# Two mixers of a two-block transformer stack: the second mixer's end reordered by token halves with head norms from per-token sums, and the score products of two 16-head attentions made over 128 rows

### Which function is being tuned?

```python
rel = jax.nn.relu(jnp.einsum('bthd,bsd->bths', iqb, ik) * idx_scale)     # 8 indexer heads of 64
score = jnp.einsum('bths,bth->bts', rel, iwb)
score = jnp.where(causal[None], score, -jnp.inf)
_, sel = lax.top_k(score, topk)                                          # 64 of up to 256 keys
...
o = o * lax.rsqrt(jnp.mean(o * o, axis=-1, keepdims=True) + EPS) * norm_g.reshape(D_HEADS, D_VAL)
return o.reshape(B_, S_, D_HEADS * D_VAL) * jax.nn.silu(gate)
```

### What was edited?

The second mixer's end: the index scores of half 0 are made over its 128 keys alone; the scores of half 1 come one block later, their relus go into eight places of their own (the free `hg_QL1`, `hg_KL1`), and DVE finishes half 0 before it begins half 1. The sums of squares are taken per token: eight products with one column of ones, so that 128x8 sums stand with the tokens on the partitions; root and reciprocal are made of those eight columns, spread along a diagonal (`hg_f`), and turned back to all partitions by two products of ones with 512 columns (`ho_root`). Norm gain and gate are multiplied in within the second round of half 1. High and low parts are made in two instructions of 512 columns each. PE no longer waits for `hg_y` before `spin`, which has 10 turns as in the other attentions.

The two 16-head attentions: queries are used as whole 128-row chunks, and the keys are stored twice the size with zeros in the other head's half (`ml_kB`, `sw_k`); rows 96 to 127 of `ml_q` and `ml_k` are zeroed. POOL writes the zeros, ahead of its loads of tables; the copies of keys are split in two by halves (`copy_halves` on ACT, two products on DVE for `swa_in` 8).

```diff
 (order of groups)
     scores(0)
-    odd_in(2, 3)
+    odd_in(2)
     scores(1)
-    odd_in(4)
     for h in range(4):
         g(("ho", h), "act")
-    odd_in(5)
-    for h in range(4):
-        g(("ho_sq", h), "act")
+    odd_in(3)
+    g(("ho_sq",), "act")
+    odd_in(4, 5)
+    for half in range(2):
+        g(("ho_root", half), "dve")
     odd_in(6, 7)
 (POOL)
             added(pool, "peer1")
+            pool.memset(ml_kB[64:128, 0], 0.0).then_inc(zero_rows, 1)
+            pool.memset(ml_kB[0:64, 1], 0.0).then_inc(zero_rows, 1)
+            pool.wait_ge(zero_rows, 1)
+            pool.memset(ml_q[96:128], 0.0).then_inc(zero_rows, 1)
+            pool.wait_ge(zero_rows, 3)
+            pool.memset(ml_k[96:128], 0.0).then_inc(zero_rows, 1)
             pool.dma_start(ml_neg, c_neg).then_inc(ml_in, 16)
...
             added(pool, "ffn0")
+            pool.memset(sw_k[64:128, 0], 0.0).then_inc(zero_rows, 1)
+            pool.memset(sw_k[0:64, 1], 0.0).then_inc(zero_rows, 1)
             pool.dma_start(sw_bias, c_swa).then_inc(sw_in, 16)
+            pool.wait_ge(zero_rows, 6)
 (PE)
                     if i == ATT_LAG_PT:
-                        if kind == "dsa":
-                            pe.wait_ge(hg_y, 3)
-                        spin(16 if kind == "dsa" else 10)
+                        spin(10)
...
-                    pe.matmul(ps[:, 0:T], od_iq[r, hd // 2, tt * P:(tt + 1) * P], od_ik[r, :],
+                    span = (tt + 1) * P
+                    pe.matmul(ps[:, 0:span], od_iq[r, hd // 2, tt * P:(tt + 1) * P], od_ik[r, 0:span],
...
-            lin("odd_in", [5], hn)
+            lin("odd_in", [3], hn)
+            ps = bank(("ho_sq",))
+            pe.wait_ge(ho_sq_s, 1)
             for hd in range(4):
-                norm(("ho_sq", hd), [sq[:, hd, :]], ho_sq_s, hd)
+                for tt in range(NT):
+                    last = pe.matmul(ps[:, hd * NT + tt:hd * NT + tt + 1], sq[:, hd, tt * P:(tt + 1) * P], ones[:, 0:1],
+                                     start=True, stop=True)
+            last.then_inc(group_done, 1)
+            lin("odd_in", [4, 5], hn)
+            pe.wait_ge(ho_spread, 1)
+            for half in range(2):
+                pe.matmul(bank(("ho_root", half))[:, :], ones, hg_f[:, half * 512:(half + 1) * 512],
+                          start=True, stop=True).then_inc(group_done, 1)
             lin("odd_in", [6, 7], hn)
...
-            attention("mla", lambda hd: [ml_q[0:96, hd, :]] if hd < 8 else [half_rows(ml_qB, (hd - 8) // 2, hd % 2)],
-                      lambda hd: [ml_k[0:96, hd, :]] if hd < 8 else [half_rows(ml_kB, (hd - 8) // 2, hd % 2)],
+            pe.wait_ge(zero_rows, 4)
+            attention("mla", lambda hd: [ml_q[:, hd, :]] if hd < 8 else [ml_qB[:, (hd - 8) // 2, :]],
+                      lambda hd: [ml_k[:, hd, :]] if hd < 8 else [ml_kB[:, hd % 2, (hd - 8) // 2, :]],
...
-            attention("swa", lambda hd: [half_rows(sw_q, hd % 8, hd // 8)],
-                      lambda hd: [sw_k[64 * (hd // 8):64 * (hd // 8) + 64, :]],
+            pe.wait_ge(zero_rows, 6)
+            attention("swa", lambda hd: [sw_q[:, hd % 8, :]], lambda hd: [sw_k[:, hd // 8, :]],
 (ACT)
+            def copy_halves(key, dst):
+
+                ps = take(key)
+                act.activation(dst[0:64, 0], ps[0:64, 0:T], ACT.Copy)
+                act.activation(dst[64:128, 1], ps[64:128, 0:T], ACT.Copy).then_inc(read_by["act"], 1)
...
-            for hd in range(4):
-                act.activation(sq[:, hd, :], hg_o[:, hd, :], ACT.Square).then_inc(ho_sq_s, 1)
-            odd_in(5)
-            for hd in range(4):
-                root(("ho_sq", hd), 128, sq[:, 4 + hd, :])
-            odd_in(6, 7)
-            for hd in range(4):
-                high(od_yH[:, 4 + hd, :], hg_o[:, hd, :])
+            act.activation(sq[:, 0:4, :], hg_o, ACT.Square).then_inc(ho_sq_s, 1)
+            odd_in(3)
+            root(("ho_sq",), 128, small[:, 48:56], 8)
+            odd_in(4, 5, 6, 7)
+            for half in range(2):
+                high(od_yH[:, 4 + 2 * half:6 + 2 * half, :], hg_o[:, 2 * half:2 * half + 2, :],
+                     ("ho_root", half))
 (DVE; the loops over both halves side by side, with the four head norms behind them, are replaced by)
+            def outputs_by_root():
+
+                read_of(dve, ("ho_sq",))
+                link(dve.reciprocal(small[:, 48:56], small[:, 48:56]))
+                dve.tensor_tensor(hg_f.rearrange("p (a b) -> p a b", a=8), spread(ident, 1, 8),
+                                  spread(small[:, 48:56], 2, P), ALU.mult).then_inc(ho_spread, 1)
+                dve.wait_ge(silu_s, 1)
+                for hd in range(4):
+                    last = dve.scalar_tensor_tensor(hg_o[:, hd, :], hg_o[:, hd, :], V("odd_hg_norm", hd),
+                                                    od_hg[:, hd, :], ALU.mult, ALU.mult)
+                link(last)
...
+                link(dve.tensor_tensor(sc, sc, neg, ALU.add))
+                for k in range(DSA_TOPK // 8):
+                    link(dve.max(best, sc))
+                    link(dve.match_replace(sc, best, sc, GONE))
+                    if tt == 0 and k == 3:
+                        feed(dve, NO[("is", 1, 0)])
+                    if tt and k == 1:
+                        outputs_by_root()
+                    if tt and k == 4:
+                        feed(dve, NO[("odd_in", 5)])
...
+            for half in range(2):
+                ps = take(("ho_root", half))
+                two = hg_o[:, 2 * half:2 * half + 2, :]
+                dve.tensor_tensor(two, two, ps[:, :].rearrange("p (a b) -> p a b", a=2),
+                                  ALU.mult).then_inc(read_by["dve"], 1)
+            for half in range(2):
+                place = (FULL, slice(4 + 2 * half, 6 + 2 * half), FULL)
+                low(od_yL[place], hg_o[:, 2 * half:2 * half + 2, :], od_yH[place]).then_inc(hg_y, 1)
```

More of the change, by code:

```diff
@@ L398, in build_stacks @@
                 ("ml_nf", [3, 256], F32))
+        _, ml_kB = stage(("ml_before", [MEM0], F32), ("ml_kB", [2, 4, 256], F32))
         sw_q, sw_k, sw_v, sw_bias, sw_own = stage(
-            ("sw_q", [8, 256], F32), ("sw_k", [256], F32), ("sw_v", [2, 128], F32), ("sw_bias", [32, 256], F32),
+            ("sw_q", [8, 256], F32), ("sw_k", [2, 256], F32), ("sw_v", [2, 128], F32), ("sw_bias", [32, 256], F32),
             ("sw_own", [2, 128], F32))
@@ L1255, in root @@
                     ps = take(key)
-                act.activation(dst, ps[:, 0:T], ACT.Sqrt, bias=eps,
+                act.activation(dst, ps[:, 0:cols], ACT.Sqrt, bias=eps,
                                scale=1.0 / n).then_inc(read_by["act"], 1)
@@ L1548, in scores @@
             def scores(tt):
+                if tt:
+                    act.wait_ge(group_done, NO[("level", LEVELS[-1], 1)] + 1)
                 for hd in range(8):
                     ps = take(("is", tt, hd))
-                    i = tt * 8 + hd
-                    if i >= 2:
-                        act.wait_ge(rel_used, i - 1)
-                    act.activation(od_rel[:, i % 2, :], ps[:, 0:T], ACT.Relu,
+                    if tt == 0 and hd >= 2:
+                        act.wait_ge(rel_used, hd - 1)
+                    act.activation(relevance(tt, hd), ps[:, 0:(tt + 1) * P], ACT.Relu,
                                    scale=64 ** -0.5).then_inc(read_by["act"], 1)
@@ L1610, in _ @@
             ml = [ml_cq[:, 0, :], ml_cq[:, 1, :], ml_ckv, ml_kr[0:96, 0, :], ml_kr[0:96, 1, :]] + [
-                b[:, m, :] for b in (ml_qB, ml_kB) for m in range(4)]
+                ml_qB[:, m, :] for m in range(4)]
             for m in range(13):
-                copy(("mla_in", m), ml[m], rows=96 if m in (3, 4) else P)
+                if m < 9:
+                    copy(("mla_in", m), ml[m], rows=96 if m in (3, 4) else P)
+                else:
+                    copy_halves(("mla_in", m), ml_kB[:, :, m - 9, :])
                 if m == 2:
@@ L2125, in _ @@
-                    dve.wait_ge(rel_used, i + 1)
-            link(dve.tensor_tensor(od_sc, od_sc, od_neg, ALU.add))
-            for k in range(DSA_TOPK // 8):
-                for tt in range(NT):
-                    last = dve.max(small[:, 64 + 8 * tt:72 + 8 * tt], od_sc[:, tt, :])
-                link(last)
-                for tt in range(NT):
-                    last = dve.match_replace(od_sc[:, tt, :], small[:, 64 + 8 * tt:72 + 8 * tt], od_sc[:, tt, :], GONE)
-                link(last)
-                if k == 1:
-                    feed(dve, NO[("ho", 0)])
-                if k == 4:
-                    feed(dve, NO[("odd_in", 5)])
@@ L2138, in _ @@
-            link(dve.tensor_scalar(od_sel, od_sc, -3.2e38, None, ALU.is_lt))
-            link(dve.tensor_scalar(od_sel, od_sel, -1.0, -NEG, ALU.add, ALU.mult))
-            link(dve.tensor_tensor(od_sel, od_sel, od_neg, ALU.add))
-            dve.wait_ge(silu_s, 1)
-            for hd in range(4):
```

(21 more changed lines are left out.)

32 lines of the change are left out of this document (16 added, 16 removed).

### What did one profiled run look like?

The page is one execution under the profiler, slowest core; times in us unless marked ns, Lnnn a source line. Parts: engine busy times, 40 slices in busy tenths (PEclk is TensorE's granted clock), DMA queues, the critical chain, the costliest instruction groups (busy, mean ns, idle before and its releaser), DMA issues.

```text
span 2955.6 us, 57297 instructions
## 1 busy us (share of the span) xinstructions
PE 2808.0 (95%) x19570; PEld 2622.8 (89%) x19570; DVE 2016.0 (68%) x4328; ACT 1471.5 (50%) x2419; POOL 354.6 (12%) x201
## 2 busy tenths in 40 slices
PE   6899899999999998979999999999999799999998
PEld 6889899999988887868899999988888779998998
DVE  5556954887467766686689788557766766665665
ACT  4445344444455555455544544445555565445544
POOL 0003784000000000000079200000000000000000
PEclk8999999999999999889999999999999899999999
DMA  4434466455666664323345544566666424552455
GB/s 155 171 143 172 172 205 207 176 176 180 223 249 245 239 240 173 143 86 143 115 175 199 199 173 176 203 237 242 242 238 245 152 101 157 186 216 113 163 187 178
DMA packets 140453, 546.20 MB, mean 185 GB/s; under 512 B 15785, under 2 KB 81593, under 8 KB 83617
## 3 DMA queue, kind: packets, MB, share of 16 engines
q1 hardware_dynamic: 63216, 455.38, 42.6%
q10 hardware_dynamic: 73728, 67.14, 7.2%
q0 software_dynamic: 3376, 21.88, 1.9%
HBM read 505.53 MB, written 40.91 MB: 185 GB/s over the span
## 4 chain that ended last, share of the span: by engine, by line
PE 73%; DVE 9%; DMA 6%; POOL 5%; ACT 4%; issue 2%; SPq 0%; ACTq 0%; DVEq 0%
PE bank L758 21%; PE bank L759 21%; PE bank L760 21%; POOL wL L527 5%; DMA ring<-in_w_stream 4%; PE bank L972 4%; ACT wH L517 2%; DVE wL L527 2%; PE bank L867 1%; DMA act_parked<-act_out 1%; PE bank L889 1%; PE bank L880 1%; PE bank L854 1%; PE bank L771 1%; DVE sq L1716 0%
## 5 line engine op out<-in xcount | busy, mean ns | idle before, releaser
L527 DVE TENSOR_TENSOR wL<-ring,wH 128x1024 fp32r<-128x1024 f32 x742 | 906.7, 1225 | 649.6 <-ACT wH L517 646.3
L517 ACT ACTIVATE wH<-ring 128x1024 fp32r<-128x1024 f32 x864 | 909.0, 1055 | 424.1 <-DMA ring<-in_w_stream 206.7
L758 PE MATMUL bank<-hnH,wH 128*128 128x256 f32 x3648 | 1057.1, 290 | 34.4 <-POOL wL L527 12.5
L759 PE MATMUL bank<-hnL,wH 128*128 128x256 f32 x3648 | 1038.8, 285 | 0.0
L760 PE MATMUL bank<-hnH,wL 128*128 128x256 f32 x3648 | 1038.3, 285 | 0.0
L758 PEld LDWEIGHTS bank<-hnH,wH 128*128 128x128 f32 x3648 | 705.8, 193 | 44.0 <-POOL wL L527 13.5
L759 PEld LDWEIGHTS bank<-hnL,wH 128*128 128x128 f32 x3648 | 706.6, 194 | 0.4
L760 PEld LDWEIGHTS bank<-hnH,wL 128*128 128x128 f32 x3648 | 705.7, 193 | 0.0
L758 PE MATMUL bank<-wH,wgtH 128*128 128x512 f32 x1024 | 400.1, 391 | 5.0 <-issue 4.5
L760 PE MATMUL bank<-wH,wgtL 128*128 128x512 f32 x1024 | 399.6, 390 | 0.0
L759 PE MATMUL bank<-wL,wgtH 128*128 128x512 f32 x1024 | 399.5, 390 | 0.0
(11 more groups left out here) (361 smaller groups left out, 3437.6 us busy)
## 6 DMA issues: line engine op xcount, KB each, us to landing
ring<-in_w_stream SPq DMA_DIRECT2D x432, 1024.0 KB, 4.9
act_parked<-act_out ACTq DMA_DIRECT2D x256, 128.0 KB, 3.2
act_in<-act_parked ACTq DMA_DIRECT2D x256, 128.0 KB, 2.7
sw_bias<-in_c_swa POOLq DMA_DIRECT2D x1, 4096.0 KB, 15.4
relb_rows<-rel_table POOLq DMA_DIRECT2D x1, 2048.0 KB, 9.5
h_parked<-h POOLq DMA_DIRECT2D x2, 1024.0 KB, 6.7
h_back<-h_parked POOLq DMA_DIRECT2D x2, 1024.0 KB, 6.3
od_relb<-relb_rows POOLq DMA_DIRECT2D x2, 1024.0 KB, 7.6
```

What stands on the lines that cost most here:

```text
L517: eng.activation(wH[:, b % NBUF, :], raw(b), ACT.Copy).then_inc(w_high, 1)
L527: eng.tensor_tensor(wL[:, b % NBUF, :], raw(b), wH[:, b % NBUF, :].bitcast(F32), ALU.subtract).then_inc(w_low, 1)
L758: pe.matmul(dst, lh, rh, start=start, stop=False, skip_group_check=True)
L759: pe.matmul(dst, lh, rl, start=False, stop=False, skip_group_check=True)
```

### How long did it take before?

| | us |
|---|---|
| median of three runs | 2962.82 (2958.47 to 2964.54) |
| the profiled execution, its own time | 2957.36 |
| its span | 2955.6 |
| PE busy | 2808.0 (95%) |
| DVE busy | 2016.0 (68%) |
| ACT busy | 1471.5 (50%) |
| mean granted TensorE clock | 0.976 of full speed |

### Faster or slower?

Run time went down by 0.72%.

The changed kernel takes 2937.43 us in the median (2928.85 to 2938.60, 6 runs), the kernel before 2955.23 us (2950.28 to 2964.54, 6 runs, three of them those of the first table). The ratio of the means is 0.9928 with a 95% interval of 0.9907 to 0.9950: about 21 us (15 to 27), against 22.3 forecast. The medians lie 17.8 us apart. The profiled execution took 2930.42 us, its span is 2928.6 us.

The account below looks back on a forecast made before the run. PE's own instructions bound most of the chain, DVE the second mixer's end. Mixer 10.0 less 0.8 is 9.2, plus products 13.1, 22.3 us: 2935.1 from the profiled execution, 2940 predicted as median, range 2930 to 2951.

Parts of the forecast that it names:

- The mixer's end: DVE from first index score to first attention instruction of `dsa`: 36.6 us against 46.6, attention 10.0 us earlier (8.5 to 11.5).
- sums and masks: DVE's sums of index scores over heads, 3.0 us for half 0 and 4.1 for half 1, plus masks 0.8.
- sixteen rounds: Eight top-k rounds per half on DVE (largest, load of values, removal): 0.70 us over 128, 0.96 over 256, 13.3 together.
- low parts: Six low parts of weights made by DVE at the mixer's end, 1.14 to 1.23 us each, 7.0 together, as before.
- the wait: DVE's wait at the mixer's end for ACT's last high part of weights: 0.65 us, before 0.90.
- norms: Head norms at the mixer's end: 12.15 us before, 5.8 after, about 6.4 of the 10.0 us gain.
- The unseen instructions: Spread diagonal, small reciprocal and PSUM products at the mixer's end, each allowed half to twice its price; gain 8.5 to 11.5.
- What the order by halves is worth: Rounds of half 0 were to fill DVE's idle waits for ACT and PE between halves, 2 us of the 10.0.
- What the cover gives back: `dsa` starts at the lower clock after about 6 us of PE idleness: cold pairs cost 1.3 us, shorter `spin` returns 0.5, net 0.8.
- The products: 128-row score products save 4.6 us in `mla` heads 8 to 15 and 8.5 in `swa`, 13.1 together.
- Products that run together: Given up by 128 rows: overlap of products on different rows, as index scores do; nothing runs together in the attentions now.
- Zeros and copies at nothing: Zeroing on POOL and extra key copies cost nothing, hidden under other work; uncovered, zeros about 6 and 1 us, ACT copies 1.2.

Follow-up runs that it names:

- e5: Changed kernel, but DVE sums the scores of both halves first and runs their rounds in turn, as the kernel before did; timed once, 2947.06 us.
- e8: Changed kernel with 32 filler products instead of 10 ahead of the first turn of `dsa`, started at the same signal; timed once, 2936.70 us.
- e6: Changed kernel, but the row maximum of `swa` leaves the sinks out, which shortens DVE's instruction; timed once, 2930.92 us.
- e7: Changed kernel plus 160 unread products of 128 columns behind `mla`'s fillers, in blocks of 32 by rows (128, 64, 96, in turn); timed once, 2970.33 us.
- e10: Changed kernel plus 112 unread products of 256 columns behind `mla`'s fillers, in blocks of 16 (128 rows, 64, in turn, by twos); timed once, 2954.26 us.
- e3: Changed kernel, but heads 0 to 7 of `mla` take score products over 64 rows, leaving out the rotary part; timed once, 2939.07 us.
- e2: Kernel before with only the score products changed (128 rows, zero halves of keys), the old mixer's end kept; 0.42% or 12 us faster than before.
- e9: Changed kernel with the rounds of both halves in turn and 35 fillers ahead of `dsa`; median 2933.42 us, ratio 0.9909 to the kernel before.

### Why was the prediction right?

- *The mixer's end.* Forecast 36.6 us for DVE, measured 37.08. Term by term: sums and masks 8.3 (7.9), sixteen rounds 13.6 (13.3), selection 2.0 (1.95), low parts 6.9 (7.0), the wait 0.63 (0.65), norms 5.7 (5.8). The wait of 0.34 for ACT, in the sums, was not in the forecast. The unseen instructions, bounded by half and double, came where they were put: the small reciprocal 0.19, the spreading 1.22, the products from PSUM 1.28.
- *What the order by halves is worth* the prediction had wrong. It gave about 2 us of its 10 to the rounds of half 0, which were to fill the idle waits between the halves. Before, these waits were 0.34, 0.74 and 1.29 us; in e5, which sums both halves first, 0.34 and 0.62 are left, and the stretch is 1.9 us shorter. Most of the waits went with other parts of the change (which one was not tried), and the order costs more than it fills. The sum came out because it priced the rounds one by one, at 13.3 us.
- *What the cover gives back.* 0.8 forecast, 0.79 and 0.98 measured, by the way that the prediction gave: six us idle, the first items of `dsa` at 0.57, full clock from 1322 on. Both terms of it are there. With the cold start gone (e8) `dsa` takes 18.95 us: 1.2 less than 20.17 (1.3 forecast for the cold pairs), and 0.4 less than the 19.38 of before, whose fillers ended after DVE's first items (0.5).
- *The products.* The two attentions gave 4.4 and 7.6 us against 4.6 and 8.5. The pairs are as forecast or better (1.66; 1.67 to 1.69 for 1.70). For `swa` the reason was wrong and the number right by luck: the prediction had DVE set the pair, at 1.70, and e6 shows that PE does; DVE is busy for 17.64/12 = 1.47 us of a pair, not 1.58. What was mis-sized is the count: 16 pairs times the difference. Between the 16 maxima over 256 columns lie 15 gaps. Twelve fell from 2.23 to 1.67 or 1.69 in the mean; the first three, 1.72, 1.78 and 2.24 us before, to 1.53, 1.09 and 2.22, 0.9 us together. The rest, 0.8 to 1.1 us of the 8.5, did not come.
- *The mechanism was half told.* The prediction said that a 64-row product is entered and left without a load in advance. e7 and e10 say more exactly what does it: the change between 64 and 128 rows, 0.14 us each way in e3 and e7 and 0.19 in e10, and not the height. The rule that spoke against this part, that a product of few rows takes as long as one of 128 (the Trainium skill, "TensorE: Matmul & The Clock Gate", section "Why this matters for your kernels"), agrees with the blocks of one height (0.12 us for 64 rows and for 128 in e10) and says nothing of the changes. Another page has them: the Trainium skill, "TensorEngine Tiling (Array Packing)", section "Key Properties", says that changing the tiling mode drains TensorE. That agrees with both edges in e3 and with the blocks, if 64 and 128 rows are two modes; it gives no price, and the price here is 0.14 to 0.19.
- *Products that run together.* The prediction counted the 0.13 us of an index score pass against the 0.35 of an attention's pass as something given up. e10 takes 0.12 us a product in a plain series of 256 columns, one after the other, so that row shows no gain from running together. At 128 columns there is one: the changed kernel's index scores of half 0 start in pairs 0.01 us apart, a pair every 0.11 us (five of them from 1276.87 to 1277.31), where e7 takes 0.11 for each product.
- *Zeros and copies at nothing.* No row contradicts it: POOL's six zeroings take 6.1 us in the changed kernel, the stretches of either attention lost what the pairs account for, and PE has no new wait ahead of `mla` or `swa`.
- *What the sum left out* is mainly the clock in places that the change doesn't touch. Behind the output turns of `dsa` both profiles of before show one and both of the changed kernel none (3.40 us at 0.51 in before, from 1350.00 on: 3.40 x 0.49 = 1.7 us). Behind those of `mla` it is the reverse, at about the same price (the row from 2421 above): of the fourteen profiles, none of the three with the old products in heads 8 and up shows it, and ten of the eleven with the new ones do (e10, with its products ahead, does not). So it goes with the new products, a small price of them; what in them brings it was not tried. At the output turns of `swa` both profiles of before stand at the lower clock (3.5 us for the 16 turns) and both of the changed kernel at the upper (1.97). And the first profile of before ran at 0.54 for 15 us in the next feed-forward (1506.6 to 1521.6), which its second didn't (1.00); e2 and e5 show such a drop there too, so it is no effect of the change. It lies in the stretch that makes 3.8 of the 7 us between the first pair's -26.9 and the second's -20.0.
- *The time itself.* The forecast of 2940 lies 2.6 us from the measured median, and that is in part luck: it was counted from a median of 2962.8 for the kernel before, which six runs put at 2955.2. From there the same sum gives 2932.9.

### What carries over to other kernels?

Price a product by its neighbours: here a product on half the rows between products on all of them paid about 0.14 us to enter and 0.14 to leave (0.19 between products of 256 columns), and padding it with zeros to the full height cost nothing that a row shows, since the padding was made elsewhere. When an engine's stretch bounds a stage, list every instruction of it with a price from the nearest row; here six such terms came within 0.5 us of 37. Filler products kept the clock where they reached from the last work to within 1.1 us (e8) and 1.3 us (e9) of the next; where 3.63 us without work lay before them they ran cold and were late themselves, and where 6.09 us lay behind them the next work began cold.

### What was not expected of the hardware?

- The granted clock fell while the records show PE busy all the time: in e7 and e10 1.7 and 2.9 us into the block of 64 and 128 rows in turn, from 1.00 to 0.50. In e10 it came back after 7 us. In e7 it stayed at 0.50 through 18 us of blocks of one height and of 96 and 128 rows. So products that fill PE's records did not by themselves keep the clock up; why is open.
- Executions differ by up to 12.4 us before the second mixer's end is reached, in code that is the same in all (the first index score at 1275.07 in e7, at 1287.45 in e5). A single span can't tell an effect of 2 us here; the length of a stretch between two events of one trace can: DVE's stretch was 37.06 to 37.10 us in the nine profiles that have its new form unedited.
